# Splitting streamed weights into high and low parts a panel at a time instead of half a panel at a time

## The chip, the cores and the metric

The kernel runs on one NeuronCore of a Trainium2 chip. The metric is the device time of one execution in microseconds (us), as the median of several executions. Five engines of the core are spoken of: PE (TensorE, the matrix engine), ACT (ScalarE), DVE (VectorE), POOL (GpSimd, almost unused here) and SP (SyncE, which issues most DMAs). Each runs its own instructions in order, and they are tied together by semaphores.

## The reference, cut to what matters

Two transformer blocks are computed one after the other on the same 256 tokens of width 2048, everything in fp32. The first mixes tokens with a gated recurrence (hgrn2) and windowed attention and has a feed-forward of 8192 with squared relu; the second has adaptive layer norm (scale, shift and gate from a vector `c`), differential attention, indexed sparse attention and a SwiGLU feed-forward.

```python
def first_block(x, ...):
    z = rmsnorm(x, norm_mix) @ w_in
    ...
    mixed = sigmoid(g_hg) * (o_hg @ w_hg_out) + sigmoid(g_at) * (o_at @ w_at_out)
    x = x + mixed @ w_out
    return x + square(relu(rmsnorm(x, norm_ffn) @ w_up)) @ w_down

def second_block(x, c, ...):
    shift_a, scale_a, gate_a, shift_f, scale_f, gate_f = split(silu(c) @ w_ada + b_ada, 6)
    proj = (rms_norm(x, g_attn_pre) * (1 + scale_a) + shift_a) @ w_in
    ...
    x = x + gate_a * rms_norm(concat([diff_out, dsa_out]) @ w_o, g_attn_post)
    h = rms_norm(x, g_ffn_pre) * (1 + scale_f) + shift_f
    ff = (silu(h @ w_gate) * (h @ w_up)) @ w_down
    return x + gate_f * rms_norm(ff, g_ffn_post)
```

Nearly all of the work is in the products of 256 tokens with large fp32 weight matrices, each of which is read once.

## The kernel before, in words

**Weights as a stream.** All weight matrices but `w_ada` are read as one stream of 428 panels. A panel holds 4 blocks of 128 rows by 512 columns, so that in the local memory (SBUF) it is 128 partitions by 2048 fp32 numbers, 1 MB. Its two halves are 1024 columns each (`HALF`), so the stream has 856 halves, numbered h; half h belongs to panel h // 2. SP loads panel p into slot p % 4 of `raw` as soon as the low parts of the panel that lay in that slot before are written (`load`, L285 to L291, a wait on `wl_ready`).

**The split.** TensorE multiplies numbers of a shorter format (fp32r), so each weight is used as the sum of a high part and a low part. ACT's `feed` (L1082 to L1110) copies a half of `raw` to `wh`, which rounds it; DVE's `feed` (L1786 to L1800) writes `raw - wh` to `wl`. Both `wh` and `wl` are rings of `WH_SLOTS` = 4 halves, two panels (L88). ACT waits until its panel is loaded and until half h - 4, which lay in the same place of the ring, has been used (`half_used`); DVE waits for ACT's copy (`wh_ready`); PE waits for DVE's (`wl_ready`) before each half of its work.

**PE's loops.** Three functions use a panel half by half and raise `half_used` after each half:
- `step` (L472 to L498) makes 4 tiles of 128 output columns by 256 tokens out of 4 panels (8 halves). For each half and tile it does two matmuls of 512 columns with `wh` (L488; 512, since high and low parts of the tokens stand side by side) and two of 256 with `wl` (L492). Below, the word step also means such a run of 8 halves on all engines.
- `across` (L500 to L535) makes rows of tokens by 512 output columns, with three matmuls per block (L517 to L519).
- `narrow_step` (L996 to L1017) has three matmuls of 256 per block (L1010 to L1012).

**The order of the work around it.** The order on each engine is written out by hand. In the loop over the 8 halves of a step, ACT and DVE call `feed` for the half that is 4 ahead of the one that PE is to use. Work of other kinds stands in the same queues between two feeds or after the eighth:
- adaptive norm: behind some feeds ACT issues a DMA for a piece of `w_ada` (`ada_load`, L1111 to L1116, which waits until DVE has used the piece that lay in its place), and DVE multiplies and adds a piece (`ada_add`, L1802 to L1812). Which feeds is written in `ADA_PLACES` (L93 to L109), by the half that PE is then at; the odd and even halves are both among them.
- at the end of a step ACT copies half of each tile's sums out of the accumulators (`copy_halves`, L1118 to L1128, 4 copies to `te`) and DVE adds the other half (`total`, L1830 to L1834).
- in the first block's feed-forward (layer `LF1`, 4 chunks of 16 panels of `w_up`, in 4 steps, and 16 of `w_down`, with `across`), each of the 4 `w_up` steps of a chunk then goes on, on ACT in `hidden` (L1469 to L1489) and on DVE in `ffn_up` (L2295 to L2327): DVE makes 4 totals, 4 products with the norm's factor (L2317) and 4 squared relus (L2321), ACT copies their high parts (L1488), and DVE subtracts for the low parts (L2326). Only then do ACT and DVE come to the feeds of the next step's loop.
- in the second block's feed-forward (layer `LF2`, 22 steps that make gate and up columns together), `gated` (ACT L1725 to L1737, DVE L2572 to L2587) goes the same way with silu on ACT and two products on DVE.
- where the tokens of a new layer are normalised, the same engines fill `hs`, the operand of the next layer (for `LF2`: `rows_fill`, called at L2570, whose DVE operations are at L1864, L1906 and L1916; PE turns the rows at L573).
- in the first projection (`L1`), ACT takes exponentials of 128 by 1024 at a step's end (L1296 to L1299), which wait for subtractions on DVE (L2084).

What the split calls look like, and the wait of PE:

```python
    act.wait_ge(half_used, h + 2 * dp + 1)                 # L1089, half h - 4 has been used
    pe.wait_ge(wl_ready, 2 * (p + dp) + h + 9)             # L482, each half is waited for by itself
```

(`dp` is 0 but in loops that are written once for several chunks.)

Of the kernel before, what the change touches and what calls it, by code (L numbers as in the profile page):

```python
# [19 lines left out]
ACT = mybir.ActivationFunctionType  # L20
ALU = mybir.AluOpType
# [29 lines left out]
HALF = 1024  # L51
# [29 lines left out]
WH_SLOTS = 4  # L81
# [39 lines left out]
def build(nc, x, norm_mix, w_in, lb_logits, hg_norm, q_norm, k_norm, sinks, w_hg_out, w_at_out,  # L121
# [9 lines left out]
    with ctx:  # L131
# [3 lines left out]
        def at(name, shape, dt, kb):  # L135

            return nc.alloc_sbuf_tensor_at(name, shape, dt, offset=base + int(kb * 1024))

        raw = at("raw", [P, RAW_SLOTS, 2048], F32, 0)
        wh = at("wh", [P, WH_SLOTS, HALF], F32R, 32)  # L140
        wl = at("wl", [P, WH_SLOTS, HALF], F32R, 48)
# [114 lines left out]
        def sem(name):  # L256
            if name not in sems:
                sems[name] = ctx.enter_context(nc.semaphore(name))
            return sems[name]

        raw_loaded = [sem(f"raw_loaded{i}") for i in range(RAW_SLOTS)]
        wh_ready, wl_ready, half_used = sem("wh_ready"), sem("wl_ready"), sem("half_used")
# [818 lines left out]
        def _(act):  # L1081
            def feed(h, dp):  # L1082

                if h >= N_HALVES:
                    return
                slot, q = (h // 2) % RAW_SLOTS, h % 2
                if q == 0:
                    act.wait_ge(raw_loaded[slot], PANEL_INC * (h // 8 + 1) + PANEL_INC // 4 * dp)
                act.wait_ge(half_used, h + 2 * dp + 1)  # L1089
                nc.scalar.activation(wh[:, h % WH_SLOTS, :], raw[:, slot, HALF * q:HALF * (q + 1)], ACT.Copy  # L1090
                                     ).then_inc(wh_ready, 1)
                at_half = h + 2 * dp - 4
                if at_half == 2 * LG.panel + 50:
                    act.wait_ge(sem("swa_out_lo"), 8)
                for n in ADA_LOADED.get(at_half, []):
                    ada_load(n)
                if at_half in ADA_OUT:
                    m = ADA_OUT[at_half]
                    act.wait_ge(ada_folded, m + 2)
                    act.dma_start(ada_spill[m], ada_part[:].rearrange("p i j -> p (i j)")).then_inc(ada_spilled, 16)  # L1100
                if at_half in ADA_BACK:
                    m = ADA_BACK[at_half]
                    act.wait_ge(ada_spilled, 16 * (m + 1))
                    if m:
                        act.wait_ge(ada_read, m)
                    quarters = ada_spill[m].rearrange("(r c) (i j) -> c r i j", r=4, i=4)
                    for i in range(4):
                        act.dma_start(ada_quarters[32 * i:32 * i + 32, :, :], quarters[:, :, i, :]
                                      ).then_inc(ada_back, 16)

            def ada_load(n):  # L1111

                chunk, k = n // 16, n % 16
                act.wait_ge(ada_used, n + 1)
                act.dma_start(ada_ring[k % 4], w_ada_2[0, k * P:(k + 1) * P, 1024 * chunk:1024 * chunk + 1024]
                             ).then_inc(ada_loaded[k % 4], 16)  # L1116
# [42 lines left out]
            def last_steps():  # L1159

                for d in range(4):
                    p = L4.panel + 4 * d
                    for h in range(8):
                        feed(2 * p + h + 4, 0)
                        if (d, h) == (0, 3):
                            mixed_high(3)
                        if d and h == 1:
                            row_squares(R_OUT, x_rows, d - 1, across_summed, 2 * d - 2, junk=unused_out)
                        if d == 3 and h in (2, 4, 6):
                            ffn_high(h // 2 - 1)  # L1170
# [59 lines left out]
            for h in range(4):  # L1230
                feed(h, 0)
                first_high(h)
# [17 lines left out]
            for s in range(2):  # L1250
                for h in range(8):
                    feed(8 * s + h + 4, 0)
                    if s == 0 and h < 4:
                        first_high(4 + h)
                    if (s, h) == (0, 6):
                        act.wait_ge(sem("vectors_turned"), 2)
                        nc.scalar.activation(cols[:, ND:NCOL], ps[:, 4, P + ND:P + NCOL], ACT.Copy
                                             ).then_inc(sem("cols_ready"), 1)
                        nc.scalar.activation(bada, ps[:, 4, 0:96], ACT.Copy).then_inc(sem("cols_ready"), 1)
                        act.dma_start(dup[:], k_dup).then_inc(sem("masks_loaded"), 16)  # L1260
                    if (s, h) == (1, 1):
                        setup_funcs()
                    if s == 1 and h in (3, 7):
                        trig_table(h // 4)
                copy_halves(s, 0, 4 * s + 4, 0)
# [398 lines left out]
            for i in range(6):  # L1664
                p = L7N.panel + 4 * i
# [18 lines left out]
            for d in range(2):  # L1684
                p = L7V.panel + 4 * d
# [5 lines left out]
            for s in range(4):  # L1691
                p = L8A.panel + 2 * s
# [6 lines left out]
            for s in range(4):  # L1699
                p = L8B.panel + 2 * s  # L1700
# [38 lines left out]
            for c in range(2):  # L1739
                for s in range(8):  # L1740
                    gated(LF2.panel + 48 * c + 4 * s, LF2.step + 8 * c + s, (16 * c, 2 * s))
                for d in range(4):
                    p = LF2.panel + 48 * c + 32 + 4 * d
# [15 lines left out]
            for d in range(4):  # L1759
                p = LF2.panel + 120 + 3 * d  # L1760
# [15 lines left out]
        def _(dve):  # L1776
# [9 lines left out]
            def feed(h, dp):  # L1786

                if h >= N_HALVES:
                    return
                slot, q = (h // 2) % RAW_SLOTS, h % 2  # L1790
                dve.wait_ge(wh_ready, h + 2 * dp + 1)
                nc.vector.tensor_tensor(wl[:, h % WH_SLOTS, :], raw[:, slot, HALF * q:HALF * (q + 1)],  # L1792
                                        wh[:, h % WH_SLOTS, :], ALU.subtract).then_inc(wl_ready, 1)
                at_half = h + 2 * dp - 4
                if at_half in ADA_FOLDED:
                    ada_fold(ADA_FOLDED[at_half])
                if at_half in ADA_CLOSED:
                    ada_close(ADA_CLOSED[at_half])
                if at_half in ADA_ADDED:
                    ada_add(ADA_ADDED[at_half] // 16, ADA_ADDED[at_half] % 16)  # L1800

            def ada_add(chunk, k):  # L1802

                dve.wait_ge(ada_loaded[k % 4], 64 * chunk + 16 * (k // 4 + 1))
                if k == 0:
                    dve.wait_ge(ada_folded, chunk + 1)
                    ins = nc.vector.tensor_scalar(ada_acc[:], ada_ring[0], csil[:, 0:1], None, ALU.mult)
                else:
                    dve.wait_ge(ada_used, 16 * chunk + k + 4)
                    ins = nc.vector.scalar_tensor_tensor(out=ada_acc[:], in0=ada_ring[k % 4], scalar=csil[:, k:k + 1],  # L1810
                                                         in1=ada_acc[:], op0=ALU.mult, op1=ALU.add)
                ins.then_inc(ada_used, 1)  # L1812

            def ada_fold(chunk):

                dve.wait_ge(ada_used, 16 * chunk + 20)
                if chunk:
                    dve.wait_ge(ada_spilled, 16 * chunk)
                link(nc.vector.transpose(ada_turned[:], ada_acc[:]))
                nc.vector.tensor_reduce(ada_part[:].rearrange("p i j -> p j i"),  # L1820
                                        ada_turned[:].rearrange("p (j i c) -> p j i c", i=4, c=32), AX.X, ALU.add
                                        ).then_inc(ada_folded, 1)

            def ada_close(chunk):
                dve.wait_ge(ada_back, 64 * (chunk + 1))
                sums = mod[:, 8 * chunk:8 * chunk + 8]
                link(nc.vector.tensor_reduce(sums, ada_quarters[:].rearrange("p r j -> p j r"), AX.X, ALU.add))
                nc.vector.tensor_tensor(sums, sums, bada[:, 8 * chunk:8 * chunk + 8], ALU.add).then_inc(ada_read, 1)
# [707 lines left out]
            for s in range(3):  # L2536
                p = L8B.panel + 2 * s
# [51 lines left out]
            for c in range(2):  # L2589
                for s in range(8):  # L2590
                    gated(LF2.panel + 48 * c + 4 * s, LF2.step + 8 * c + s, (16 * c, 2 * s))
                for d in range(4):
                    p = LF2.panel + 48 * c + 32 + 4 * d
# [21 lines left out]
            for d in range(4):  # L2615
                p = LF2.panel + 120 + 3 * d
# [78 lines left out]
```

## Time and profile before

| | before |
|---|---|
| median of 3 runs | 2508.11 us (2507.94 to 2508.81) |
| profiled execution, device time | 2507.55 us |
| its span in the profile | 2505.8 us |
| its mean granted TensorE clock | 0.995 of full speed |
| PE busy | 2471.1 us (99% of the span) |
| DVE busy | 1779.0 us (71%) |
| ACT busy | 1228.2 us (49%) |

The span is the time from the first to the last recorded instruction of the profiled execution; the device time of the same execution is 1.75 us more. In rows of groups, `out<-in xcount | busy, mean ns of one | idle before, releaser` are the columns. In a timeline, a row gives the start, the length from the first start to the last end, the engine, the line, the operation and how many of it ran back to back; in brackets stands the idle time of the engine before it and what ended that. `ACTq` is the issue of a DMA on ACT's queue.

### The profile page before, as it was taken

What the parts mean: (1) busy time and instruction counts of PE and PEld (TensorE: products, weight loads), DVE (VectorE), ACT (ScalarE), POOL (GpSimd) and SP (SyncE); (2) the same over time, 40 slices, a digit from 0 to 9 for tenths busy, and PEclk for the clock granted to TensorE, in tenths of its full rate; (3) what the DMA queues carried; (4) which work ended last, traced back from release to release, by engine and by line L of the source; (5) the groups of instructions that cost most, each with busy time, mean ns of one, the idle gap of its engine ahead of it and who ended that gap; (6) DMA issues with size and microseconds to landing.
All of it is one profiled execution on the core that took longest, in us unless ns stands there. A gap on an engine that the chain in (4) does not pass through costs nothing.

```text
span 2505.8 us, 33149 instructions
## 1 busy us (share of the span) xinstructions
PE 2471.1 (99%) x13297; PEld 2105.5 (84%) x13297; DVE 1779.0 (71%) x2425; ACT 1228.2 (49%) x1801; POOL 0.2 (0%) x4
## 2 busy tenths in 40 slices
PE   8999999999999999999999999999999999999998
PEld 7888877888888888888887899877788888888887
DVE  6557667677788888788888768776766556665555
ACT  6456456444544444443444444565545444443553
POOL 0000000000000000000000000000000000000000
PEclk9999999999999999999999999999999999999999
DMA  7555544888778879879778555455677667667554
GB/s 262 195 185 178 173 165 169 311 309 277 261 260 301 285 264 323 279 260 328 262 279 299 175 190 158 155 178 202 205 235 239 214 213 239 219 194 209 186 184 134
DMA packets 324775, 573.32 MB, mean 229 GB/s; under 512 B 28659, under 2 KB 124301, under 8 KB 323725
## 3 DMA queue, kind: packets, MB, share of 16 engines
q1 hardware_dynamic: 277484, 449.45, 54.3%
q10 hardware_dynamic: 47136, 121.75, 13.7%
q8 instruction: 105, 1.72, 0.3%
q14 instruction: 50, 0.40, 0.0%
HBM read 561.42 MB, written 8.60 MB: 227 GB/s over the span
## 4 chain that ended last, share of the span: by engine, by line
PE 96%; DVE 2%; ACT 1%; issue 1%; DMA 0%; ACTq 0%; DVEq 0%; SPq 0%
PE ps L488 28%; PE ps L517 15%; PE ps L519 14%; PE ps L518 14%; PE ps L492 14%; PE ps L1010 2%; PE ps L1011 2%; PE ps L1012 2%; ACT wh L1090 1%; DVE wl L1792 0%; DVE ts L1916 0%; DMA xin<-x 0%; PE ps L939 0%; PE ps L757 0%; PE ps L895 0%
## 5 line engine op out<-in xcount | busy, mean ns | idle before, releaser
L1792 DVE TENSOR_TENSOR wl<-raw,wh 128x1024 fp32r<-128x1024 f32 x856 | 1041.0, 1224 | 688.7 <-ACT wh L1090 686.5
L1090 ACT ACTIVATE wh<-raw 128x1024 fp32r<-128x1024 f32 x856 | 899.4, 1058 | 1070.8 <-PE ps L519 503.7
L488 PE MATMUL ps<-hs,wh 128*128 128x512 f32 (+1 forms) x3152 | 994.4, 397 | 0.9 <-DVE hs L1864 0.5
L492 PEld LDWEIGHTS ps<-hs,wl 128*128 128x128 f32 (+1 forms) x3152 | 592.9, 188 | 141.2
L492 PE MATMUL ps<-hs,wl 128*128 128x256 f32 (+1 forms) x3152 | 620.6, 278 | 0.0
L488 PEld LDWEIGHTS ps<-hs,wh 128*128 128x128 f32 (+1 forms) x3152 | 481.4, 189 | 3.0 <-issue 1.1
L517 PE MATMUL ps<-wh,ff 128*128 128x512 f32 x864 | 336.1, 389 | 0.0
L518 PE MATMUL ps<-wl,ff 128*128 128x512 f32 x864 | 336.1, 389 | 0.0
L519 PE MATMUL ps<-wh,ff 128*128 128x512 f32 x864 | 336.1, 389 | 0.0
L517 PE MATMUL ps<-wh,hs 128*128 128x512 f32 x640 | 256.7, 401 | 0.0
L519 PE MATMUL ps<-wh,hs 128*128 128x512 f32 x640 | 250.0, 391 | 0.0
L518 PE MATMUL ps<-wl,hs 128*128 128x512 f32 x640 | 249.3, 390 | 0.0
L519 PEld LDWEIGHTS ps<-wh,ff 128*128 128x128 f32 x864 | 162.2, 188 | 34.0
L517 PEld LDWEIGHTS ps<-wh,ff 128*128 128x128 f32 x864 | 162.2, 188 | 33.5
L518 PEld LDWEIGHTS ps<-wl,ff 128*128 128x128 f32 x864 | 162.2, 188 | 33.0
L517 PEld LDWEIGHTS ps<-wh,hs 128*128 128x128 f32 x640 | 120.2, 188 | 29.4 <-issue 5.5
L519 PEld LDWEIGHTS ps<-wh,hs 128*128 128x128 f32 x640 | 120.1, 188 | 26.3
L518 PEld LDWEIGHTS ps<-wl,hs 128*128 128x128 f32 x640 | 120.4, 188 | 23.0
L1810 DVE SCALAR_TENSOR_TENSOR ada_acc<-ada_more,sm_cols,ada_acc 128x1024 f32<-128x1024 f32 x96 | 122.8, 1279 | 0.0
L1010 PE MATMUL ps<-hs,wh 128*128 128x256 f32 x384 | 109.9, 286 | 0.0
L1011 PE MATMUL ps<-hs,wl 128*128 128x256 f32 x384 | 108.6, 283 | 0.0
L1012 PE MATMUL ps<-hs,wh 128*128 128x256 f32 x384 | 108.6, 283 | 0.0
(291 smaller groups left out, 1741.6 us busy)
## 6 DMA issues: line engine op xcount, KB each, us to landing
raw<-w_in SPq DMA_DIRECT2D x112, 1024.0 KB
raw<-w_down SPq DMA_DIRECT2D x108, 1024.0 KB
raw<-w_up SPq DMA_DIRECT2D x64, 1024.0 KB
ada_w<-w_ada ACTq DMA_DIRECT2D x96, 512.0 KB, 5.6
ada_more<-w_ada ACTq DMA_DIRECT2D x96, 512.0 KB, 6.2
raw<-w_gate SPq DMA_DIRECT2D x88, 512.0 KB
raw<-w_up SPq DMA_DIRECT2D x88, 512.0 KB
raw<-w_out SPq DMA_DIRECT2D x16, 1024.0 KB
```

The source lines that it names most:

```text
L488: nc.tensor.matmul(ps[0:m, b, :], wh[:, slot, w0:w0 + m], rhs(n, k), start=k == 0, stop=False)
L492: mm = nc.tensor.matmul(ps[0:m, b, 0:T], wl[:, slot, w0:w0 + m], rhs(n, k)[:, 0:T], start=False, stop=k == 4 * panels - 1)
L517: nc.tensor.matmul(sums, hi, wh[:, slot, w], start=k == 0, stop=False)
L518: nc.tensor.matmul(sums, hi, wl[:, slot, w], start=False, stop=False)
L519: mm = nc.tensor.matmul(sums, lo, wh[:, slot, w], start=False, stop=k == 2 * last + 1)
L1010: nc.tensor.matmul(sums, wh[:, slot, w0:w0 + m], hs[:, k, 0:T], start=k == 0, stop=False)
L1011: nc.tensor.matmul(sums, wl[:, slot, w0:w0 + m], hs[:, k, 0:T], start=False, stop=False)
L1012: mm = nc.tensor.matmul(sums, wh[:, slot, w0:w0 + m], hs[:, k, T:2 * T], start=False, stop=k == ND - 1)
L1090: nc.scalar.activation(wh[:, h % WH_SLOTS, :], raw[:, slot, HALF * q:HALF * (q + 1)], ACT.Copy).then_inc(wh_ready, 1)
L1792: nc.vector.tensor_tensor(wl[:, h % WH_SLOTS, :], raw[:, slot, HALF * q:HALF * (q + 1)], wh[:, h % WH_SLOTS, :], ALU.subtract).then_inc(wl ...
L1810: ins = nc.vector.scalar_tensor_tensor(out=ada_acc[:], in0=ada_ring[k % 4], scalar=csil[:, k:k + 1], in1=ada_acc[:], op0=ALU.mult, op1=ALU ...
```

## The change

ACT and DVE do nothing at an even half. At an odd half, ACT copies the whole panel with one instruction of 128 by 2048 and raises `wh_ready` by 2, after the panel is loaded and after the two halves that lay in its place of the ring have both been used; DVE then subtracts the whole panel with one instruction and raises `wl_ready` by 2. There are 428 of each where there were 856. The rings, their size, PE's code and SP's code stay as they are, as does what follows in `feed` (the adaptive norm's work at a half, even or odd).

```diff
--- before.py
+++ after.py
@@ -1084,11 +1084,12 @@
                 if h >= N_HALVES:
                     return
                 slot, q = (h // 2) % RAW_SLOTS, h % 2
-                if q == 0:
+                if q == 1:
                     act.wait_ge(raw_loaded[slot], PANEL_INC * (h // 8 + 1) + PANEL_INC // 4 * dp)
-                act.wait_ge(half_used, h + 2 * dp + 1)
-                nc.scalar.activation(wh[:, h % WH_SLOTS, :], raw[:, slot, HALF * q:HALF * (q + 1)], ACT.Copy
-                                     ).then_inc(wh_ready, 1)
+                    act.wait_ge(half_used, h + 2 * dp + 1)
+                    first = (h - 1) % WH_SLOTS
+                    nc.scalar.activation(wh[:, first:first + 2, :], raw[:, slot, :].rearrange("p (q n) -> p q n", q=2), ACT.Copy
+                                         ).then_inc(wh_ready, 2)
                 at_half = h + 2 * dp - 4
                 if at_half == 2 * LG.panel + 50:
                     act.wait_ge(sem("swa_out_lo"), 8)
@@ -1788,9 +1789,11 @@
                 if h >= N_HALVES:
                     return
                 slot, q = (h // 2) % RAW_SLOTS, h % 2
-                dve.wait_ge(wh_ready, h + 2 * dp + 1)
-                nc.vector.tensor_tensor(wl[:, h % WH_SLOTS, :], raw[:, slot, HALF * q:HALF * (q + 1)],
-                                        wh[:, h % WH_SLOTS, :], ALU.subtract).then_inc(wl_ready, 1)
+                if q == 1:
+                    dve.wait_ge(wh_ready, h + 2 * dp + 1)
+                    first = (h - 1) % WH_SLOTS
+                    nc.vector.tensor_tensor(wl[:, first:first + 2, :], raw[:, slot, :].rearrange("p (q n) -> p q n", q=2),
+                                            wh[:, first:first + 2, :], ALU.subtract).then_inc(wl_ready, 2)
                 at_half = h + 2 * dp - 4
                 if at_half in ADA_FOLDED:
                     ada_fold(ADA_FOLDED[at_half])
```

## Rows read from the trace of the kernel before

**Rows 1.** The profile page: busy time of each engine, and the chain by engine.

```profile
PE 2471.1 (99%) x13297; PEld 2105.5 (84%) x13297; DVE 1779.0 (71%) x2425; ACT 1228.2 (49%) x1801; POOL 0.2 (0%) x4
...
PE 96%; DVE 2%; ACT 1%; issue 1%; DMA 0%; ACTq 0%; DVEq 0%; SPq 0%
```

**Rows 2.** Groups of DVE and ACT instructions, each shape by itself.

```profile
L1792 DVE TENSOR_TENSOR wl<-raw,wh 128x1024 fp32r<-128x1024 f32 x856 | 1041.0, 1224 | 688.7 <-ACT wh L1090 686.5
...
L2326 DVE TENSOR_TENSOR ff<-ts,ff 128x256 fp32r<-128x256 f32 x64 | 22.8, 421 | 0.0
...
L1090 ACT ACTIVATE wh<-raw 128x1024 fp32r<-128x1024 f32 x856 | 899.4, 1058 | 1070.8 <-PE ps L519 503.7 <-PE ps L492 450.3 <-PE ps L1012 69.1
...
L1304 ACT ACTIVATE z<-z 128x2048 f32<-128x2048 f32 x3 | 5.7, 1916 | 0.0
```

**Rows 3.** Waits: who waited for what; total us, times, longest us.

```profile
DVE wl L1792 <- ACT wh L1090: 686.5, 615, 3.8
ACT wh L1090 <- PE ps L519: 503.7, 312, 4.7
```

**Rows 4.** Timeline of ACT around a step end in LF1.

```profile
861.57 1.06 ACT L1090 ACTIVATE wh<-raw 128x1024 fp32r<-128x1024 f32 x1 [1.67 <-PE ps L492]
...
868.12 1.43 ACT L1488 ACTIVATE ff<-ts 128x256 fp32r<-128x256 f32 x4 [4.40 <-DVE ts L2321]
...
869.45 2.94 ACT L1090 ACTIVATE wh<-raw 128x1024 fp32r<-128x1024 f32 x3
```

**Rows 5.** Timeline of DVE over the same step end.

```profile
863.80 1.28 DVE L1810 SCALAR_TENSOR_TENSOR ada_acc<-ada_more,sm_cols,ada_acc 128x1024 f32<-128x1024 f32 x1
...
869.00 1.43 DVE L2326 TENSOR_TENSOR ff<-ts,ff 128x256 fp32r<-128x256 f32 x4
870.53 1.23 DVE L1792 TENSOR_TENSOR wl<-raw,wh 128x1024 fp32r<-128x1024 f32 x1
```

**Rows 6.** PE: the third panel's first matmul; busy times of a window of 16 panels.

```profile
872.51 0.40 PE L488 MATMUL ps<-hs,wh 128*128 128x512 f32 x1
...
839.08:928.25 89.17, 89.17 (x514) 77.81 (x513) 71.89 (x98) 40.49 (x56) 0.00 (x0) 1.00 0.78 264
```

**Rows 7.** Timelines of ACT, DVE and PE at the end of the chunk's last step.

```profile
936.33 1.99 ACT L1090 ACTIVATE wh<-raw 128x1024 fp32r<-128x1024 f32 x2
...
938.55 1.28 DVE L1810 SCALAR_TENSOR_TENSOR ada_acc<-ada_w,sm_cols,ada_acc 128x1024 f32<-128x1024 f32 x1
...
939.14 0.39 PE L517 MATMUL ps<-wh,ff 128*128 128x512 f32 x1
```

**Rows 8.** Timelines of ACT and PE around a step end in LF2.

```profile
1839.27 2.00 ACT L1090 ACTIVATE wh<-raw 128x1024 fp32r<-128x1024 f32 x2
...
1845.54 0.40 PE L488 MATMUL ps<-hs,wh 128*128 128x512 f32 x1
```

**Rows 9.** PE after two pauses; windows with granted clock (PEclk, third from the right).

```profile
1370.92 0.69 PE L573 MATMUL ps<-ident,a_rows 128*128 128x128 f32 x2 [2.59 <-DVE a_rows L1906]
...
247.93 0.93 PE L597 MATMUL ps<-psq,sel 128*32 128x256 f32 x6 [1.02 <-ACT psq L1193]
...
245.90:249.00 3.10, 2.08 (x17) 0.61 (x16) 2.76 (x3) 3.08 (x5) 0.00 (x0) 1.00 0.77 266
...
1373.96:1378.65 4.69, 4.69 (x21) 4.07 (x21) 4.63 (x11) 2.72 (x6) 0.00 (x0) 0.66 0.26 96
1378.65:1381.89 3.24, 3.24 (x23) 2.89 (x22) 3.24 (x5) 1.07 (x2) 0.00 (x0) 1.00 0.56 135
```

**Rows 10.** Timelines of ACT and PE at the exponentials in L1.

```profile
204.83 3.18 ACT L1090 ACTIVATE wh<-raw 128x1024 fp32r<-128x1024 f32 x3
...
206.75 0.63 PE L488 MATMUL ps<-hs,wh 128*128 128x512 f32 x2
```

**Rows 11.** Timelines of PE and DVE at the start of LF2.

```profile
1762.54 0.76 PE L488 MATMUL ps<-hs,wh 128*128 128x512 f32 x1 [0.18 <-issue]
...
1763.10 1.22 DVE L1792 TENSOR_TENSOR wl<-raw,wh 128x1024 fp32r<-128x1024 f32 x1
```

## The prediction, made before the changed kernel had run

> **What bounds the kernel now.** I read the page's busy times first: PE is busy for 2471.1 of 2505.8 us, and the chain that ended last is PE for 96% [rows 1]. So the time is PE's work plus its pauses. ACT and DVE can cost time only by being late with a panel, and a faster split gains nothing by itself.
>
> Next the groups by form, for the price of the split: 1.06 us for a half on ACT, 1.22 on DVE [rows 2].
>
> Then the waits: ACT waited 312 times, 503.7 us in all, for PE at L519 to use a half, and DVE waited 615 times for ACT's copy [rows 3]. ACT and DVE are held back by the ring, which PE empties, and they do their split at once when it lets them. What matters is how much time lies between the ring's letting go and PE's need.
>
> Last the timelines where ACT and DVE have other work between two splits. A step end in LF1 is the tightest that repeats. I call the new step's panels A, B and C. ACT copies B's second half at 861.57 and comes back to the split at 869.45, after waiting 4.40 us for DVE's squared relus [rows 4]. DVE does its totals, products, relus and low parts until 870.43 and then C's first half until 871.76 [rows 5]. PE needs it at 872.51 [rows 6]: 0.75 us to spare, in the kernel before.
>
> **The change, part by part.**
>
> *The instructions.* The only 128 x 2048 activation in the trace takes 1.92 us on ACT; two halves would be 2.12, my upper end. For DVE, 256 columns take 0.421 and 1024 take 1.224 [rows 2], so a column costs (1224 - 421) / 768 = 1.046 ns and 2048 columns 1.224 + 1024 x 1.046 ns = 2.29 us; upper end 2.45. I take 1.92 and 2.29. That saves about 0.20 us a panel on ACT and 0.16 on DVE, on engines with idle time: nothing for the end. No DMA is added; a raw slot is freed a little later, since its first half no longer ends early, but SP's wait was for the second half already.
>
> *Where nothing else stands between.* The ring lets go when a panel is used; the next but one must be split while PE works on the next, 89.17 / 16 = 5.57 us [rows 6]. The new chain is 1.92 + 2.29 = 4.21. So 1.3 us are left and PE doesn't pause. These stretches, most of the 428 panels, cost nothing; if the cover went (a copy held up by over 1.3 us), each would cost what is above it.
>
> *LF1, step ends before another step.* B's copy starts at 861.57 [rows 4] but takes 1.92, to 863.49; the subtraction, 2.29, ends at 865.78. What is behind it on DVE, the adaptive norm's add, started at 863.80 [rows 5]: 2.0 later, and with it the totals, relus and low parts, and ACT's high parts, which wait for the relus. ACT's copy of C starts at 869.45 + 2.0 = 871.45, ends at 873.37; DVE's subtraction (its low parts ended at 870.43 + 2.0) ends at 875.66. PE needs it at 872.51: 3.15 late. I add 0.2 for three hand-overs between engines (an estimate; the rows have gaps of under 0.1 between such events): 3.4. With the upper prices B's subtraction ends at 866.14, the shift is 2.34 and C is ready at 876.36, 3.85 late, or 4.05 with hand-overs. Three per chunk, four chunks: **12 x 3.4 = 41 us** (38 to 49).
>
> *LF1, the last step of a chunk.* As above, until ACT's copy at 936.33 + 2.0 = 938.33, ending at 940.25. An add at 938.55 that followed the first half's subtraction now precedes the panel's; behind the low parts' shifted end it runs to about 940.6. The subtraction ends at 942.9, PE needed it at 939.14 [rows 7]: 3.75. **4 x 3.75 = 15 us.**
>
> *LF2, step ends.* The same shift of 2.0; ACT's copies were to start at 1839.27, PE needs them at 1845.54 [rows 8]. 1839.27 + 2.0 + 1.92 + 2.29 = 1845.48, with 0.2 for hand-overs 0.14 late, some 15 times: **2 us** (0, or 0.6 x 15 = 9 with the upper prices).
>
> *L1's exponentials.* Whole panel behind them: 204.83 + 1.92 + 2.29 = 209.04 against a need at 206.75 [rows 10], 2.3 late; the subtractions that the exponentials wait for move behind a whole panel's, by 0 to 2.0, for which I take 1.2. **3.5 us** (2.3 to 4.3).
>
> *Start of LF2.* PE started at 1762.54 while DVE was only then to split the second half, at 1763.10 [rows 11]. If the whole panel is split in that place it is ready at 1763.10 + 2.29 = 1765.39 at the earliest: **3 us**.
>
> *Other starts.* The kernel's first panel, the narrow end of L1, the attention heads in the gates and projections, the first steps of layers and the last down step are some 14 more places where other work stands ahead of a panel. No row shows them after the change; each lies between 0 (a slack of 1.3 or more) and 4.2 (the whole chain exposed). I take 1.5, since the two worked ones stand at 3 only because PE was close behind: **21 us** (0 to 59).
>
> *The clock.* A pause of 2.59 us before 1370.92 was followed by a window of 4.69 us at clock 0.66, then 1.00 again; one of 1.02 wasn't, at 247.93 [rows 9]. PE at 0.66 loses a third: 4.69 x 0.34 = 1.6 us. The 16 pauses of LF1 and the two above are of 3 us or more, longer than the one that was followed by a fall: **18 x 1.6 = 29 us**. No row shows a fall after such a pause amid full work; the lower end is 0, the upper twice as much, 58.
>
> *Sum.* 41 + 15 + 2 + 3.5 + 3 + 21 + 29 = 114.5; 2507.55 + 114.5 = 2622.1. The profiled execution, which all this is against (its span and 1.75 us around it), lies 0.56 below the median: **2622.6**.
>
> **The rivals.**
>
> *The clock doesn't fall.* PE's pauses lie amid dense matmuls, unlike those of [rows 9], and the clock may hold. For it: 1.02 us was borne. Against it: 2.59 wasn't. 2622.6 - 29 = 2594.
>
> *The clock stays low longer,* up to twice 1.6 per pause, because a step end's pause comes every 22 us: 2622.6 + 29 = 2652. The trace has no two pauses so close.
>
> *A panel's instruction costs two halves* (a two-part access might): LF1 then costs 12 x 4.05 + 4 x 4.4, LF2 9, so some 17 more: 2640. Against it: 1916 ns [rows 2].
>
> *Not slower.* The two engines save 0.20 and 0.16 us a panel [rows 2] and the ring still covers every place. It decides only if the tail of an LF1 step, 3.15 us late by the sum, were that much shorter: DVE's adds and totals would have to overlap B's and C's splits, but all of it stands back to back on two engines that work in order [rows 4, 5], so the rows speak against it. The 18 worked pauses and 14 starts would then gain at most what a panel saves, 32 x 0.36 = 11: 2497 to 2508. The Trainium skill ("VectorE: DVE Perf Modes", the section on the TRN2 errata) has the rule behind the saving: operations of VectorE and ScalarE from SBUF pay a fixed extra time per instruction, which one large instruction pays once. The trace agrees, with 1.92 for one against 2 x 1.06 [rows 2]; its rule favours this change and says nothing of what has to wait for the larger piece.
>
> *The change doesn't do what it says.* It would be so if PE still got halves by themselves; but `wl_ready` rises only after the whole panel, so no chance of its own.
>
> **How the numbers follow.** Forecast 0.58, clock holds 0.20, clock low longer 0.12, two halves' cost 0.07, not slower 0.03. The likeliest gives 2622.6. Its unknown terms (other starts 0 to 59, LF1 -3 to +9, LF2 -2 to +7) don't all go one way; with the clock's cases I take 2575 to 2670. Below lies the clock holding with most starts covered, above the clock low longer with most of them exposed. A measurement of this kernel can tell about 0.2%, 5 us: faster 0.01 and same 0.02 are the fifth case shared out; slower 0.97.
>
> **What would show it.** In the changed kernel's profile ACT and DVE have 428 instructions of about 1.92 and 2.29 us. PE has idle time before L488 with DVE's subtraction as what ended it, about 3.4 us, once per LF1 step, and before L517 at a chunk's first down panel; after each the granted clock is near 0.6 for some us. LF2's step ends show little or nothing. PE's busy time grows by the clock's share, since a matmul at a low clock takes longer. Wrong would be: no idle time at LF1's step ends (the tail was not as tight as I read it), idle time in plain stretches (my 1.3 us are not there), or a clock that stays at 1.00.

## The result: 187 us longer, beyond the range

The changed kernel takes 2694.72 us (median of 3 runs, 2691.47 to 2696.36). That is 186.6 us more than the kernel before, or 1.0742 times its time, with an interval of 1.0728 to 1.0757. The forecast was 2622.6 us and its range ended at 2670. The sign and the place that weighed most (LF1) were right, the amount wasn't: 114.5 us were forecast, and the profiled execution, at 2691.47 us, is 183.9 above the 2507.55 of the one before. Below, 184 us stands where the two traces are compared, and 187 us where an experiment's time is set against the two medians. Each experiment was run once; the kernel before took 2507.83 to 2508.60 us beside them.

First the page of the changed kernel: busy times, then the two groups of the split.

```profile
PE 2533.3 (94%) x13297; PEld 2136.4 (79%) x13297; DVE 1728.7 (64%) x1997; ACT 1154.0 (43%) x1373; POOL 0.2 (0%) x4
...
L1795 DVE TENSOR_TENSOR wl<-raw,wh 128x2048 fp32r<-128x2048 f32 x428 | 979.8, 2292 | 911.8 <-ACT wh L1091 911.1
L1091 ACT ACTIVATE wh<-raw 128x2048 fp32r<-128x2048 f32 x428 | 818.2, 1914 | 1198.3 <-PE ps L492 433.2
```

Against [rows 1, 2]: the instructions cost what was reckoned, 1.91 us on ACT (1.92) and 2.29 on DVE (2.29), and both engines are busy for less. PE makes the same 13297 matmuls, but is busy for 62.2 us more, 2533.3 against 2471.1, and its share of the span has fallen from 99% to 94%. So the 183.8 us of span are 62 us more of busy PE and 122 us more of idle PE. The 62 are not all the clock's: about 41 of them lie in halves in which the granted clock was lower than before (the clock's bullet near the end adds them up). The other 20 or so come with the pauses, since in the records matmuls of about 0.4 us start about 0.2 us apart, and the last before a pause has no next one over it: the half that ends at 948.20, before the pause shown below, is busy for 2.94 us at a granted clock of 1.00, where a half took 2.79. So the clock cost about 41 us and the pauses about 142; 29 and 86 had been forecast.

The waits of the changed kernel (engine and line that waited, who released it; total us, times, longest):

```profile
ACT wh L1091 <- DVE ada_acc L1813: 266.1, 66, 4.4
...
PE ps L488 <- DVE wl L1795: 63.1, 31, 4.1
PE ps L517 <- DVE wl L1795: 40.7, 33, 4.3
```

PE now waits for DVE's split, 64 times. And ACT waits 266 us, ahead of its copies, for DVE's adds of the adaptive norm. In the kernel before this wait was small:

```profile
ACT wh L1090 <- DVE ada_acc L1810: 21.1, 14, 2.5
```

The prediction does not speak of this wait. The row is not a price: it books a whole idle time of ACT to what ended it last, and in much of that time ACT would have waited for PE anyway (e6_ada_late below).

Windows by stage, of the kernel before and of the changed one (columns: us, then busy us of PE, PEld, DVE, ACT and POOL, granted clock, DMA share, GB/s). They are L1 from PE's first product on, LG (the gates, with the first block's heads beside them), LY (the products with `w_hg_out` and `w_at_out`), LF1 and LF2; two stretches between are left out, L4 (the product with `w_out`) and the second block's attention.

```profile
15.30:254.70 239.40, 237.70 (x1317) 204.26 (x1315) 149.66 (x204) 138.19 (x175) 0.00 (x0) 1.00 0.60 197
254.70:480.40 225.70, 225.17 (x1199) 179.22 (x1197) 154.32 (x282) 117.78 (x220) 0.00 (x0) 1.00 0.56 193
480.40:570.16 89.76, 89.76 (x409) 74.58 (x408) 63.08 (x71) 46.44 (x54) 0.00 (x0) 1.00 0.84 307
...
660.84:1373.96 713.12, 709.29 (x3609) 602.69 (x3608) 590.90 (x734) 317.05 (x416) 0.00 (x0) 1.00 0.82 285
...
1762.54:2505.80 743.26, 734.48 (x3892) 629.83 (x3892) 456.15 (x547) 347.45 (x481) 0.00 (x0) 0.99 0.65 208
```

```profile
18.35:271.30 252.95, 242.56 (x1314) 207.93 (x1315) 145.58 (x165) 129.85 (x128) 0.00 (x0) 0.98 0.56 182
271.30:515.06 243.76, 229.39 (x1196) 180.16 (x1197) 146.14 (x242) 110.33 (x184) 0.00 (x0) 0.99 0.52 177
515.06:618.37 103.31, 94.89 (x409) 76.23 (x408) 62.75 (x57) 43.91 (x39) 0.00 (x0) 0.97 0.76 270
...
710.58:1530.01 819.43, 747.27 (x3609) 625.45 (x3609) 579.57 (x607) 294.91 (x287) 0.00 (x0) 0.95 0.72 248
...
1929.47:2689.60 760.13, 741.08 (x3892) 631.17 (x3892) 435.94 (x413) 322.67 (x348) 0.00 (x0) 0.99 0.62 204
```

LF1 is 106.3 us longer, LG 18.1, LY 13.6, L1 13.6 (and its start 3.05), LF2 16.9; what is left, 12.4 us, lies in the two stretches left out.

**An LF1 step in the changed kernel**, the same one as in [rows 4 to 6]. ACT's timeline:

```profile
937.62 1.92 ACT L1091 ACTIVATE wh<-raw 128x2048 fp32r<-128x2048 f32 x1 [4.11 <-DVE ada_acc L1813]
...
946.16 1.42 ACT L1489 ACTIVATE ff<-ts 128x256 fp32r<-128x256 f32 x4 [5.53 <-DVE ts L2324]
947.17 0.35 ACTq L1116 DMA_DIRECT2D ada_more<-w_ada  x1
947.65 3.71 ACT L1091 ACTIVATE wh<-raw 128x2048 fp32r<-128x2048 f32 x2
```

DVE's:

```profile
939.64 2.29 DVE L1795 TENSOR_TENSOR wl<-raw,wh 128x2048 fp32r<-128x2048 f32 x1 [2.53 <-ACT wh L1091]
941.85 1.28 DVE L1813 SCALAR_TENSOR_TENSOR ada_acc<-ada_more,sm_cols,ada_acc 128x1024 f32<-128x1024 f32 x1
...
947.05 1.42 DVE L2329 TENSOR_TENSOR ff<-ts,ff 128x256 fp32r<-128x256 f32 x4
...
949.66 4.49 DVE L1795 TENSOR_TENSOR wl<-raw,wh 128x2048 fp32r<-128x2048 f32 x2 [0.87 <-ACT wh L1091]
```

PE's, at panel C's first matmul:

```profile
952.01 0.80 PE L488 MATMUL ps<-hs,wh 128*128 128x512 f32 x1 [3.81 <-DVE wl L1795]
```

B is copied at 937.62; C is copied at 947.65, behind the tail; DVE has C at 949.66 + 2.29 = 951.95, and PE starts at 952.01, after a pause of 3.81 us. It is the chain that was forecast (3.4). What was not forecast: ACT came to B's copy from a wait for DVE's add, where it had waited for PE before [rows 4].

The clock after that pause, and after the next step's, in windows of the changed kernel:

```profile
952.01:957.30 5.29, 5.29 (x17) 4.53 (x17) 3.34 (x2) 0.00 (x0) 0.00 (x0) 0.50 0.79 265
957.30:960.28 2.98, 2.98 (x17) 2.58 (x17) 0.00 (x0) 0.00 (x0) 0.00 (x0) 0.93 0.97 370
980.93:985.38 4.45, 4.45 (x16) 3.85 (x17) 3.34 (x2) 0.00 (x0) 0.00 (x0) 0.62 0.74 248
```

The first half after the pause takes 5.29 us at a granted clock of 0.50, the lower level of 1.2 GHz, where a half takes 2.79 at 2.4 GHz ([rows 6], 89.17 / 32). A mean between 0.50 and 1.00 means that the clock rose within the window. So the fall costs 2.5 us there and 1.66 in the next step; 1.6 had been forecast for each.

### The profile page after: what moved, and what is told of

It is laid out like the page before. It is cut to its first block and busy times, and to the rows that moved or that the text cites. A ratio compares the mean times of both kernels' runs of the same rounds, so it can differ in the third digit from the quotient of the medians.

```text
span 2689.6 us, 32716 instructions
## 1 busy us (share of the span) xinstructions
PE 2533.3 (94%) x13297; PEld 2136.4 (79%) x13297; DVE 1728.7 (64%) x1997; ACT 1154.0 (43%) x1373; POOL 0.2 (0%) x4
## 3 DMA queue, kind: packets, MB, share of 16 engines
q10 hardware_dynamic: 47136, 121.75, 12.4%
## 5 line engine op out<-in xcount | busy, mean ns | idle before, releaser
L1795 DVE TENSOR_TENSOR wl<-raw,wh 128x2048 fp32r<-128x2048 f32 x428 | 979.8, 2292 | 911.8 <-ACT wh L1091 911.1
L1091 ACT ACTIVATE wh<-raw 128x2048 fp32r<-128x2048 f32 x428 | 818.2, 1914 | 1198.3 <-PE ps L492 433.2
L488 PE MATMUL ps<-hs,wh 128*128 128x512 f32 (+1 forms) x3152 | 1019.8, 406 | 66.5 <-DVE wl L1795 63.1
L492 PEld LDWEIGHTS ps<-hs,wl 128*128 128x128 f32 (+1 forms) x3152 | 605.4, 192 | 146.3
L492 PE MATMUL ps<-hs,wl 128*128 128x256 f32 (+1 forms) x3152 | 630.8, 282 | 0.0
L488 PEld LDWEIGHTS ps<-hs,wh 128*128 128x128 f32 (+1 forms) x3152 | 493.6, 194 | 76.6 <-DVE wl L1795 64.2
L517 PE MATMUL ps<-wh,ff 128*128 128x512 f32 x864 | 341.6, 395 | 25.7 <-DVE wl L1795 25.7
L519 PE MATMUL ps<-wh,ff 128*128 128x512 f32 x864 | 338.7, 392 | 0.0
L517 PE MATMUL ps<-wh,hs 128*128 128x512 f32 x640 | 257.9, 403 | 9.2 <-DVE wl L1795 8.1
L519 PE MATMUL ps<-wh,hs 128*128 128x512 f32 x640 | 250.7, 392 | 0.0
L517 PEld LDWEIGHTS ps<-wh,ff 128*128 128x128 f32 x864 | 164.0, 190 | 68.3 <-issue 24.9
L519 PEld LDWEIGHTS ps<-wh,ff 128*128 128x128 f32 x864 | 163.7, 189 | 34.8
L517 PEld LDWEIGHTS ps<-wh,hs 128*128 128x128 f32 x640 | 120.6, 188 | 41.5 <-issue 11.1
L519 PEld LDWEIGHTS ps<-wh,hs 128*128 128x128 f32 x640 | 120.5, 188 | 26.5
```

Source lines behind the costliest of these rows:

```text
L488: nc.tensor.matmul(ps[0:m, b, :], wh[:, slot, w0:w0 + m], rhs(n, k), start=k == 0, stop=False)
L492: mm = nc.tensor.matmul(ps[0:m, b, 0:T], wl[:, slot, w0:w0 + m], rhs(n, k)[:, 0:T], start=False, stop=k == 4 * panels - 1)
L517: nc.tensor.matmul(sums, hi, wh[:, slot, w], start=k == 0, stop=False)
L519: mm = nc.tensor.matmul(sums, lo, wh[:, slot, w], start=False, stop=k == 2 * last + 1)
L1091: nc.scalar.activation(wh[:, first:first + 2, :], raw[:, slot, :].rearrange("p (q n) -> p q n", q=2), ACT.Copy).then_inc(wh_ready, 2)
L1795: nc.vector.tensor_tensor(wl[:, first:first + 2, :], raw[:, slot, :].rearrange("p (q n) -> p q n", q=2), wh[:, first:first + 2, :], ALU.su ...
```

## The experiments

Three theories stood against each other. A: a whole panel must pass ACT and then DVE before PE may use its first half, so the hand-over has become too large for the time between the ring's letting go and PE's need. B: the ring itself, which now lets go of two halves at a time. C: the longer instructions and joint waits hold up other work on the in-order queues of ACT and DVE.

**The four ways to split.** ACT and DVE can each take the panel whole or by halves. The first three experiments kept the joint wait for both old halves, and with it the place of all copies and subtractions in the queues, at the odd half.

e1_join, ACT (DVE likewise, each half waited for and handed on by itself):

```diff
-                    nc.scalar.activation(wh[:, first:first + 2, :], raw[...], ACT.Copy).then_inc(wh_ready, 2)
+                    for g in (h - 1, h):
+                        nc.scalar.activation(wh[:, g % WH_SLOTS, :], raw[...half of g...], ACT.Copy).then_inc(wh_ready, 1)
```

> ACT still waits until both old halves are used, but copies the panel as two halves, DVE subtracts two halves, and each half is handed on by itself. Theory A (what costs is that a whole panel must pass ACT and then DVE before PE may use its first half): in an LF1 step the tail on DVE shifts by 1.25 us, where the changed kernel shifts it by 2, and panel C's first half is ready about 0.7 us late, where it was 3.8; no clock fall there; the whole time falls to about 2545 us (2520 to 2570). Theory B (what costs is that the ring lets go only of whole panels): the pauses stay at over 3 us and the time at 2680 to 2700. Theory C (the longer instructions hold up other work on the in-order queues, above all the adaptive norm's adds): as A, but with the gates and attention heads (LG, LY) back too.

Measured: 2544.46 us. PE at panel C of the same step:

```profile
894.01 0.50 PE L488 MATMUL ps<-hs,wh 128*128 128x512 f32 x1 [0.47 <-DVE wl L1795]
```

Of 187 us, 150 come back, as theory A had it; B as the only cause is out. LG's excess falls from 18.1 to 5.3 us and LY's from 13.6 to 6.4, as theory C foretold. 36 us stay.

e2_act_whole (ACT as in the changed kernel, DVE as in e1_join):

```diff
-                    nc.vector.tensor_tensor(wl[:, first:first + 2, :], ...).then_inc(wl_ready, 2)
+                    for g in (h - 1, h):
+                        nc.vector.tensor_tensor(wl[:, g % WH_SLOTS, :], ...).then_inc(wl_ready, 1)
```

> ACT copies the whole panel in one instruction, DVE subtracts two halves and hands on each. Theory A: PE waits for 1.92 + 1.22 us of the chain where it waited for 1.92 + 2.29, so an LF1 pause is about 2.5 to 2.7 us (3.8 in the changed kernel), with the clock still falling after it; the time is about 2640 us (2620 to 2660). Theory B: 2680 to 2700, since the ring is as in the changed kernel.

Measured: 2631.10 us. PE at panel C:

```profile
935.25 0.50 PE L488 MATMUL ps<-hs,wh 128*128 128x512 f32 x1 [2.68 <-DVE wl L1795]
```

The pause shrinks by 3.81 - 2.68 = 1.13 us, about one half's subtraction (2.29 - 1.22 = 1.07). But LG keeps 17.1 us of its excess: there it is ACT's whole copy that costs, since e1_join, with two copies, had 5.3.

e3_dve_whole (ACT as in e1_join, DVE as in the changed kernel):

> ACT copies two halves after the same joint wait, DVE subtracts the panel in one instruction. Theory A: DVE waits for both copies, 2.0 us where it was 1.92, so nothing is won: 2690 to 2705 us, LF1 pauses of 3.8 to 4.0 us. If ACT's instruction of 2048 columns were itself the cost, the time would fall below 2650.

Measured: 2714.50 us, 20 more than the changed kernel and 10 above the range. PE at panel C:

```profile
961.13 0.79 PE L488 MATMUL ps<-hs,wh 128*128 128x512 f32 x1 [4.03 <-DVE wl L1795]
```

Two copies instead of one give nothing as long as DVE waits for both, and their 0.2 us come on top of each pause: a pause that is already there grows by all that is added. That is 10.7 us in PE's waits for DVE (68.6 and 45.9 us before L488 and L517, against 63.1 and 40.7); most of the rest is the clock, whose mean fell from 0.978 to 0.975.

e12_dve_whole_own (the kernel before, with DVE's subtraction alone made whole):

```diff
-                dve.wait_ge(wh_ready, h + 2 * dp + 1)
-                nc.vector.tensor_tensor(wl[:, h % WH_SLOTS, :], ...).then_inc(wl_ready, 1)
+                if q == 1:
+                    dve.wait_ge(wh_ready, h + 2 * dp + 1)
+                    nc.vector.tensor_tensor(wl[:, first:first + 2, :], ...).then_inc(wl_ready, 2)
```

> The kernel before, with DVE's subtraction alone made a panel at a time; ACT copies halves, each as soon as its own old half is used. Against the run with a joint wait (2714.5 us) only the ring's part differs. By the same reckoning as for LF1 (DVE shifts by 1.15 us, panel C ready 2.4 us late) pauses there are 2.6 us where they were 4.0; 2630 to 2655 us. If the joint wait costs nothing of itself: 2700 to 2715. If the size of DVE's instruction costs little by itself: below 2560.

Measured: 2596.05 us, in none of the three ranges. PE at panel C:

```profile
911.84 0.76 PE L488 MATMUL ps<-hs,wh 128*128 128x512 f32 x1 [2.34 <-DVE wl L1794]
```

So what comes with the joint wait, which cost 36 us with halves, costs 2714.50 - 2596.05 = 118 us when DVE hands on panels: ACT's copy of a first half no longer lies beside PE's use of the second. B is wrong as the one cause and right as a partner: the two enlargements (of the hand-over, and of what the ring lets go) cost 88 and 36 us alone and 207 together. That both eat the same slack is the likely reason; no run measures the slack itself. Nor is the 118 the ring's alone: in e12_dve_whole_own ACT again copies a first half ahead of the adaptive norm's loads at even halves, and its wait for DVE's adds is 27.9 us, against 264.1 in e3_dve_whole. So theory C has a share in it, which no run here separates.

**Where the time lies.** e4_lf1_halves splits LF1's panels by halves, as before, and all others whole:

```diff
+                if LF1.panel <= (h + 2 * dp) // 2 < L7.panel:
+                    ...
                 elif q == 1:
```

> Half-wise split, as before the change, for the panels of LF1 alone; whole panels everywhere else. LF1's stages are 106 us longer in the changed trace than before (72 in its w_up steps, 34 in w_down). If the cost is made where the pauses are seen: 2588 us (2582 to 2595), LF1 back to its old length within 3 us, and LG and LY as in the changed kernel. If a late panel elsewhere only shows up in LF1: less than 90 us comes back.

Measured: 2586.31 us. LF1 in a window, whose us answer to 713.12 and 819.43 above:

```profile
710.23:1424.27 714.04, 708.72 (x3609) 602.28 (x3609) 592.14 (x734) 316.26 (x414) 0.00 (x0) 1.00 0.82 285
```

The cost is made where it is seen: LF1 is back within 0.9 us, and LG (19.1) and LY (13.5) keep theirs.

**The clock by itself.** e5_fill leaves the split as changed and puts matmuls with no use into 16 pauses (12 in w_up steps, and 4 before the third panel of a chunk's down layer, which the expectation calls the second). In `step`, and likewise in `across`:

```diff
+                    if h in fill:
+                        pe.wait_ge(tile_summed, 4 * (t + dt) + 8)
+                        for i in range(fill[h]):
+                            nc.tensor.matmul(ps[:, bank(t + 1, 0), :], hs[:, 0, 0:P], hs[:, 0, :], start=True, stop=True)
                     pe.wait_ge(wl_ready, 2 * (p + dp) + h + 9)
```

> The changed kernel, with 14 matmuls of 512 columns into a spare accumulator bank where PE is about to wait 3.8 us (before panel C of the later w_up steps and the second panel of the down layer in LF1, 16 places). They take 14 x 0.23 = 3.2 us, so they fit into the pauses. If the slow matmuls after a pause are the clock's fall for want of work: the clock stays at 1.00 there, and the excess after these pauses, 30.5 us in the changed trace, comes back: 2664 us (2657 to 2670). If the matmuls after a pause are slow for another reason (late halves, weight loads): 2690 to 2700.

Measured: 2675.99 us, 6 above the range. PE at panel C of the same step:

```profile
944.72 3.34 PE L485 MATMUL ps<-hs 128*128 128x512 f32 x14
948.70 0.50 PE L492 MATMUL ps<-hs,wh 128*128 128x512 f32 x1 [0.64 <-DVE wl L1805]
```

And the clock in the first half after it:

```profile
948.70:951.59 2.89, 2.89 (x16) 2.53 (x17) 2.89 (x2) 0.00 (x0) 0.00 (x0) 1.00 0.58 154
```

PE still cannot start before DVE is done, but the half takes 2.89 us at 1.00 instead of 5.29 at 0.50. In the w_up steps 22.6 us come back, near the 23.2 that these steps' falls cost. The down layers gain 2 of 7: PE is 1.2 us quicker through the panel after the pause (2.6 in the last chunk), but pauses for 0.5 to 0.8 us before the next two, which are split no earlier. Outside LF1 the same code was 3 us longer in LF2's first gate stage and 1 to 2 in four other stages: in two of these, L4 and LF2's last down stage, the clock fell after a pause that had no fall in the changed kernel's execution, and in LG it stayed low for longer. A total moves by some us with such falls alone. That the slow matmuls in LF1 are the clock's fall after idle time is shown.

**Order on ACT: the adaptive norm's loads.** e6_ada_late moves loads from even halves behind the next copy:

```diff
-        ADA_LOADED.setdefault(at_half + 1, []).append(n + 4)
+        ADA_LOADED.setdefault((at_half + 1) | 1, []).append(n + 4)
```

> The changed kernel, with the adaptive norm's loads that ACT issued at an even half (where ACT now has no copy to make and waits for DVE's add behind the whole panel's subtraction) issued at the next odd half, behind ACT's copy. ACT waited 266 us, 66 times, for these adds. If that wait only delays panel B's copy by about 0.5 us per step: 5 to 15 us come back, 2678 to 2690. If it is the main cause of the pauses: over 50 us come back, below 2640.

Measured: 2655.74 us, 39 less; neither guess held. The wait is down to less than a quarter:

```profile
ACT wh L1091 <- DVE ada_acc L1813: 57.9, 19, 3.7
```

So 208 us less of this wait gave 39 us. ACT's waits for PE at L492 and L519 grew from 433.2 and 426.6 us to 481.1 and 571.2: most of what the adds had held, the ring would have held. LY gives back 13.2 of its 13.6 us, LF1 17, LF2 4, where the pauses at the step ends are gone. LY shows how the wait reaches PE, in ACT's timeline of the changed kernel:

```profile
550.70 0.33 ACTq L1116 DMA_DIRECT2D ada_more<-w_ada  x1
551.13 0.39 ACTq L1431 DMA_DIRECT2D gate_hg<-gate_spill  x1
...
552.12 1.92 ACT L1091 ACTIVATE wh<-raw 128x2048 fp32r<-128x2048 f32 x1 [5.05 <-PE ps L519]
...
559.63 1.06 ACT L1459 ACTIVATE gate_hg<-gate_hg 128x1024 f32<-128x1024 f32 x1 [4.50 <-DMA gate_at<-gate_spill]
560.60 1.90 ACT L1091 ACTIVATE wh<-raw 128x2048 fp32r<-128x2048 f32 x1
```

DVE's, and PE at the panel in question:

```profile
547.18 2.29 DVE L1795 TENSOR_TENSOR wl<-raw,wh 128x2048 fp32r<-128x2048 f32 x1 [0.74 <-ACT wh L1091]
549.39 1.28 DVE L1813 SCALAR_TENSOR_TENSOR ada_acc<-ada_more,sm_cols,ada_acc 128x1024 f32<-128x1024 f32 x1
...
565.03 0.62 PE L517 MATMUL ps<-wh,ohg 128*128 128x512 f32 x1 [2.77 <-DVE wl L1795]
```

The load at 550.70 waited for DVE's add, which ended at 549.39 + 1.28 = 550.67 and stood behind a whole subtraction. Behind it on ACT's queue were the issue of the gates' loads and the next copy. The gates then landed late, ACT waited 4.50 us for them in front of another copy (1.45 us for the same gates in the kernel before), and PE paused 2.77 us for that panel's split.

**Order in LF1's tail.** e7_early splits panel C within the tail:

```diff
                     copy_halves(t, 0, p + 4, 32 * c)
+                    split(2 * p + 13, 32 * c)              # ACT: C, ahead of the relus' high parts
...
                         nc.vector.tensor_tensor(ts[:, n, :], ts[:, n, :], rstd[:, 0, :], ALU.mult)
+                    split(2 * p + 13, 32 * c)              # DVE: C, ahead of the relus
```

> The changed kernel, with panel C's split moved into the tail of each LF1 step: ACT copies C after its copies of sums and ahead of the relus' high parts, for which it waits 5 us; DVE subtracts C after the products with the norm's factor, ahead of the relus. Same instructions, another order. If the pauses come from the split standing behind the tail: C is ready at or before its need, the LF1 pauses go (of 106 us, 80 to 100 come back): 2595 to 2615 us. If ACT and DVE just have too little time in a step: the pause moves to panel D or to the relus, and less than 40 us come back.

Measured: 2652.18 us, 42.5 less than the changed kernel's median; the range was missed. The w_up steps are nearly back: 94.1 us a chunk (97.1 the first) against 107.0 (89.2 before). But the down layers are 3 us longer each. ACT's timeline there:

```profile
1013.18 0.34 ACTq L1122 DMA_DIRECT2D ada_more<-w_ada  x1
1015.72 1.73 ACTq L1122 DMA_DIRECT2D ada_w<-w_ada  x2
1017.57 1.91 ACT L1089 ACTIVATE wh<-raw 128x2048 fp32r<-128x2048 f32 x1 [3.98 <-DVE ada_acc L1827]
```

and PE at that panel, the fourth of the down layer:

```profile
1022.02 0.77 PE L517 MATMUL ps<-wh,ff 128*128 128x512 f32 x1 [4.36 <-DVE wl L1801]
```

The pause has moved one panel on, from the third to the fourth, to a copy that stands behind three loads, each waiting for an add.

e9_early_late has both changes of order:

> The two changes of order together (panel C's split moved into the tail of an LF1 step; the adaptive norm's loads of even halves issued behind the next odd half's copy), whole panels as in the changed kernel. With the early split alone LF1's pauses moved to the down layer's panel D, whose copy on ACT stood behind three loads that wait for DVE's adds. If the pauses are a matter of what stands ahead of the split on ACT and DVE: both gains add and the moved pause goes too, LF1's excess falls from 106 us to 20 to 45, the time to 2600 us (2585 to 2615). If the two gains are the same waits counted twice: 2640 to 2655.

Measured: 2594.28 us: 100 us come back with every instruction of the changed kernel still there. LF1's w_up steps are within 0.8 us a chunk of the kernel before, but for the first chunk (2.2); down layers keep 3.5 to 8.2 us, LG 18.

e10_join_late puts the same order under e1_join:

> Half-wise instructions with the joint wait for the ring, and the loads of even halves issued behind the next copy. What the joint wait left, 36 us, lies in LF1 (17), LY (6) and LG (5). If it is mostly ACT's wait for DVE's adds at even halves: LY and the down layers come back, 2515 to 2532 us. If it is the ring alone: 2540 to 2546.

Measured: 2541.75 us, as the second guess had it. LY is at its old length, but the down layers and LG keep their excess, and the 2.7 us won are less than the changed kernel's own runs differ by. So with halves the loads are little of what was left; that the rest is the joint wait follows by exclusion.

**Order on DVE in LG.** e11_lg_order does the heads' work of a half first:

```diff
             for n in range(GATE_HALVES):
-                feed(2 * LG.panel + n + 4, 0)
                 heads_of_first(n)
+                feed(2 * LG.panel + n + 4, 0)
```

> The changed kernel, with DVE's order in LG turned round: the attention heads' work of a half first, then the split. There PE waited 12 us for the heads' states and products, which stood on DVE behind a split that itself waited for ACT's whole copy. If that order is what costs in LG: its excess falls from 18 us to 5 to 10, the time to 2680 to 2688. If it is ACT's copy coming later: LG keeps 15 to 20, the time stays at 2690 to 2697.

Measured: 2683.24 us; LG's excess falls from 18.1 to 6.4. PE's waits in LG, first in the changed kernel:

```profile
PE ps L744 <- DVE oat L2201: 7.7, 7, 2.1
PE ps L678 <- DVE st L2156: 4.3, 7, 1.3
PE ps L517 <- DVE wl L1795: 4.2, 3, 3.3
```

and in e11_lg_order:

```profile
PE ps L517 <- DVE wl L1795: 5.2, 4, 3.3
```

Of the 4.2 us for the split, 3.3 are one pause at LG's start. In LG's middle PE waited for the heads' states and products, which stood on DVE behind a split that waited for ACT's whole copy.

**A deeper ring.** e8_deep has rings of three panels, with two raw slots in place of four:

```diff
-WH_SLOTS = 4
+WH_SLOTS = 6
-RAW_SLOTS = 4
+RAW_SLOTS = 2
```

> Whole-panel split with rings of three panels instead of two, and two raw slots instead of four to make room; ACT and DVE run one panel further ahead in the same places. If the ring of two panels is what leaves the whole-panel chain without cover: nearly all pauses go, 2505 to 2535 us. If two raw slots make the panels land too late: PE waits for DVE waiting for ACT waiting for DMA, and the time is over 2550.

Measured: 2654.92 us, as the second guess had it. The waits say why:

```profile
ACT wh L1089 <- DMA raw<-w_up: 206.8, 53, 7.3
...
ACT wh L1089 <- DMA raw<-w_down: 144.1, 37, 10.6
```

Where panels land in time the pauses are gone (LF2's three gate stages, 11.1 us longer in the changed kernel, are 2.75 longer; its last down stage, 4.2 longer, is as before); in LF1 the panels come late. Whether three panels with four raw slots would cost nothing was not tried: in this layout the third panel takes the room of two raw slots.

No run beat the kernel before.

## Why the prediction was wrong, step by step

- *The instructions' prices* (1.92 and 2.29 us) were right to 0.01 us, and the saving on them was worth nothing, as forecast: where the changed kernel doesn't pause, in the 8 panels that L1 works with `across`, they take 43.55 us, and 43.53 before. (The trace before has six activations of 128 by 2048, not one; all take 1.91 to 1.92 us.)
- *LF1, step ends*: the chain was right, the term too small. 12 pauses of 3.4 us were forecast; 3.77 to 3.81 came, but for two (3.40 and 4.05): 45 us in place of 41. The missing 0.4 is B's copy, which starts from a wait for an add; with the loads moved (e6_ada_late) the pauses are 3.19 to 3.25. The four in the down layers, before the third panel: 3.75 forecast, 4.10 to 4.32 measured, and smaller pauses behind them.
- *LF2's step ends* (0.14 us late) have 12 pauses of 0.41 to 0.44, 5 us in all for a forecast of 2; with the loads moved (e6_ada_late) there are none. Other places bring the stage to 16.9 us. *L1's exponentials*: 3.5 forecast, 3.74 measured. *Start of LF2*: 3 and 3.18.
- *The clock*: the forecast that it falls amid dense work held, and e5_fill shows that the idle time brings it down. The term was too small, 29 us against about 41, though within its bounds of 0 to 58. The 16 falls of LF1 cost some 30.5 us, 1.4 to 2.9 each where 1.6 stood. Five more, after the pauses that end at 18.35, 214.40, 271.30, 565.03 and 592.24, cost 1.6 to 2.9 each, 9.5 in all; only the second was among the 18. The start of LF2 was, too, but there the clock had been low before the change, as at the start of the second block's attention; these two added about 1 us.
- *Where nothing else stands between* and *other starts* are the steps that failed most: 0 and 21 us stood for them. The first said that 1.3 us of slack cover the plain stretches, and named a copy held up by more than that as the case in which they don't, without looking for what would hold it. It was there to be seen: ACT's loads at even halves wait for DVE's adds, in the places list, and the change takes away the copy that stood in front of such a load while it puts a whole subtraction in front of the add. So all that lies outside LF1, for which 32.7 us stood (the 21, the two worked starts, LF2's step ends and their clock), came to 183.8 - 106.3 = 77.5, of which some 10 are the clock's. LF1, for which 81.6 stood (41, 15 and 16 falls of 1.6), came to 106.3. e6_ada_late and e11_lg_order, which only change an order, take back 39 us (17 of them in LF1) and 11.
- *The rivals*: the clock staying at 1.00 and "not slower" are out. "Longer at the low clock" came true in part (1.4 to 2.9 us a fall, up to 3.2 stood there). None of them was the one that came: a wait on ACT's queue that the change exposes.

Theory A has the largest share, what comes with the joint wait (B, and some of C) raises it, and C has LY, most of LG and part of LF1. The shares do not add up to fixed amounts: 88 and 36 us alone became 207 together.

## What to carry to other kernels

When a hand-over between engines is made larger, reckon the whole chain (copy, subtraction, first use) against the time between the ring's letting go and the need, at the place with most other work in the queues. Then go through each in-order queue that the larger piece joins and ask for every wait in it, DMA issues too, what it waits for and whether that now stands behind the larger piece. Where the larger piece must stay, order is cheap: moving one split per step and the loads at even halves won back 100 of the 187 us here.

## What the runs showed of the hardware

After the changed kernel's pauses of 3.77 to 3.81 us amid dense matmuls, the next half ran at a mean granted clock of 0.50 (5.29 us) or 0.62 (4.45 us). The length of the pause did not decide alone: in e12_dve_whole_own three pauses of 2.34 to 2.35 us in one chunk (ending at 911.84, 938.31 and 964.78) were followed by first halves of 4.46, 4.44 and 2.89 us. In e9_early_late two pauses of 3.15 us, ending at 991.75 and 1172.25, were followed by halves of 2.85 us at 1.00 and 5.26 us at 0.50. What decides besides the length stays open here. Matmuls with no use, put into the pause, held the clock at 1.00 (e5_fill).
